# Sliding keys inside the value projections, and stacked scores for seven of eight head pairs

## The diff under test

The 192 columns of the sliding keys join the value units, so tiles 3 to 7 of the value projection are 192 columns wider and the two `kw` units with their 96 matmuls are gone; ScalarE copies the new columns out, TensorE transposes them (10 blocks), and they are split from there. For pairs 1 to 7 the score operands are laid on 128 rows: the 96 rows of the high half of the query with a third (32 rows) of its low half below, against the high half of the keys with the same third below; then high query and another third against low keys and that third. The last third is done by four matmuls of 32 rows, each on its own rows of the array and its own bank. The copies to the other partitions are made by 18 + 7 DMAs of the sync queue inside the chip. Pair 0 stays as it was. The order of the scores changes (selected and sliding of one head together), the queries are turned earlier, and one gain row is loaded later. The diff, cut:

```diff
-VALUE_COLUMNS = [*span(C_VS, NG * DV), *span(C_VW, NG * DV), *span(C_NGATE, 3 * NH)]
-VS_W, VW_AT, GATE_AT, VALUE_W = NG * DV, NG * DV, 2 * NG * DV, len(VALUE_COLUMNS)
+VALUE_COLUMNS = [*span(C_VS, NG * DV), *span(C_VW, NG * DV), *span(C_KW, DK), *span(C_KW + DK, DK), *span(C_NGATE, 3 * NH)]
+VS_W, VW_AT, KW_AT, GATE_AT, VALUE_W = NG * DV, NG * DV, 2 * NG * DV, 2 * NG * DV + NG * DK, len(VALUE_COLUMNS)
...
-    U.add("kw", "w_in", [(every, span(C_KW + g * DK, DK)) for g in range(NG)])
...
-        K.kw_hi, K.kw_lo = K.pair("kw", [DK, NG, WKEYS + NB], z + 31)
+        K.kw_hi, K.kw_lo = K.pair("kw", [P, NG, WKEYS + NB], z + 31)
...
-        K.ks_hi, K.ks_lo = K.pair("ks_split", [DK, NG, SEQ], h)
-        K.q_hi, K.q_lo = K.pair("nq_split", [DK, NH, P], h + 16)
-        self.early = K.place("v_early", [P, self.FIRST * P], F32, z + 44.5)
+        K.ks_hi, K.ks_lo = K.place("ks_hi", [P, NG, SEQ], F32R, h), K.place("ks_lo", [P, NG, SEQ], F32R, z + 42.25)
+        K.k_rest = K.place("k_rest", [P, NG, HALF], F32R, z + 50.25)
+        K.q_hi, K.q_both = K.pair("nq_stack", [P, NH, P], h + 16)
+        K.q_rest, K.q_lo = K.place("nq_rest", [P, NH, P], F32R, h + 8), K.place("nq_lo", [DK, NH, P], F32R, h + 56)
...
+                    if t >= self.FIRST and dst is not self.window_values[t - self.FIRST]:
+                        nc.scalar.activation(self.kw[:, t - self.FIRST, :], K.ps[:, t, KW_AT:KW_AT + NG * DK], ACT.Copy, scale=K.rstd[:, t:t + 1])\
+                            .then_inc(self.kw_out, 1)
...
+                    pe.wait_ge(self.kw_low, t - self.KW_BANK[0] + 1)
                 for k in range(NK):
-                    m = project(u, K.ps[:, 2 * n + h, :], P, halves[h], k)
+                    m = project(u, K.ps[:, t, :], P, halves[h], k)
                 m.then_inc(self.half0 if h == 0 else S.used, 1)
-
-        def window_keys(g, u):
-            pe.wait_ge(S.low_made, u + 1)
-            for h in range(2):
-                toks = slice(SEQ - WKEYS + self.KW_COLS[h].start, SEQ - WKEYS + self.KW_COLS[h].stop)
-                for k in range(NK):
-                    m = project(u, self.kw_bank(g, h), DK, toks, k)
-            m.then_inc(S.used, 1)
+            if n == 0:
+                pe.wait_ge(self.kw_out, WT)
+                pe.wait_ge(self.v_low, self.done[PAST])
+                for part in range(NG + 1):
+                    for g, t in [(part, t) for t in range(HB)] if part < NG else [(g, HB) for g in range(NG)]:
+                        bank, at = (self.KW_BANK[g], t * P) if part < NG else (self.LAST_BANK, g * P)
+                        m = nc.tensor.transpose(K.ps[0:DK, bank, at:at + P], self.kw[:, t, g * DK:(g + 1) * DK], K.ident[:])
+                    m.then_inc(self.kw_turned, 1)
...
-SCORES = [(0, SEL), (1, SEL), (0, WIN), (1, WIN)]
+SCORES = [(0, SEL), (0, WIN), (1, SEL), (1, WIN)]
+THIRD = P - DK
...
-PE_FIRST = "S2 u0 S0 S3 u1 S1 u2".split()
-DVE_FIRST = "B2 B0 B3 w0 B1 w1".split()
-ACT_FIRST = "w0 X2 X0 w1 X3 X1 e2".split()
-PE_ROUND = "S0 t0 t1 u0 S1 t2 a0 a1 t3 S2 a2 t4 u1 t5 a3 a4 t6 u2 S3 a5 a6".split()
-DVE_ROUND = "B0 l0 l1 B1 l2 w0 l3 l4 B2 w1 l5 l6 B3 w2 g0".split()
-ACT_ROUND = "w0 h0 h1 X0 z0 h2 z1 h3 e0 h4 w1 e1 X1 h5 h6 w2 X2 e2 f0 X3".split()
+PE_FIRST = "S0 S1 C0 u0 S2 S3 u1 u2".split()
+DVE_FIRST = "B0 B1 C0 w0 B2 B3 w1".split()
+ACT_FIRST = "X0 C0 w0 X1 X2 w1 X3 e2".split()
...
+PE_ROUND = "t0 t1 S0 S1 u0 t2 a0 t3 a1 S2 S3 t4 a2 u1 t5 a3 a4 t6 u2 a5 a6".split()
...
+STACKED = [16 * (4 + 4 + 7 + 3), 16 * 7]
+PLAIN_PAIRS = 1
...
+        copy = lambda g, dst, src: sp.dma_start(dst.bitcast(F32), src.bitcast(F32)).then_inc(K.stacked[g], 16)
+
+        def stack_keys(hi, lo, cols):
+            copy(0, hi[DK:P, :, cols], hi[THIRD:2 * THIRD, :, cols])
+            copy(0, lo[DK:P, :, cols], hi[0:THIRD, :, cols])
+
+        def stack_queries(g):
+            heads = slice(g * NH // NG, (g + 1) * NH // NG)
+            copy(g, K.q_hi[DK:P, heads, :], K.q_lo[THIRD:2 * THIRD, heads, :])
+            copy(g, K.q_both[0:DK, heads, :], K.q_hi[0:DK, heads, :])
+            copy(g, K.q_both[DK:P, heads, :], K.q_lo[0:THIRD, heads, :])
+            for r in range(4):
+                copy(g, K.q_rest[THIRD * r:THIRD * (r + 1), heads, :], K.q_lo[2 * THIRD:DK, heads, :])
+
+        keys_third = slice(2 * THIRD, DK)
+        chunks = [K.ks_hi[keys_third, :, halves[0]], K.ks_hi[keys_third, :, halves[1]],
+                  K.kw_hi[keys_third, :, 0:HALF], K.kw_hi[keys_third, :, HALF:WKEYS]]
+        sp.wait_ge(K.kw_low, NG + 1)
+        stack_keys(K.kw_hi, K.kw_lo, slice(0, WKEYS))
+        sp.wait_ge(K.kv_ks_high, NG)
+        stack_keys(K.ks_hi, K.ks_lo, slice(0, SEQ))
+        for r in (0, 1):
+            copy(0, K.k_rest[THIRD * r:THIRD * (r + 1), :, :], chunks[r])
         sp.wait_ge(K.cmp_hidden, 1)
-        for name, dst, done in (("dwin", self.dwin, self.d_win), ("dcmp", self.dcmp, self.d_win), ("dsel", self.dsel, self.d_sel)):
+        for name, dst, done in (("dsel", self.dsel, self.d_sel), ("dwin", self.dwin, self.d_win), ("dcmp", self.dcmp, self.d_win)):
             a, b = CONST_AT[name]
             sp.dma_start(dst[:], self.A["consts"][:, a:b]).then_inc(done, 16)
-        sp.wait_ge(K.kv_mapped, 2)
-        sp.wait_ge(K.kw_low, 2 * NG)
+        for r in (2, 3):
+            copy(0, K.k_rest[THIRD * r:THIRD * (r + 1), :, 0:chunks[r].shape[-1]], chunks[r])
+        S.load(sp, S.U.at[GATES[0]] + S.STAGES + 3)
+        sp.wait_ge(K.kv_q_low, NG)
+        stack_queries(0)
+        sp.wait_ge(K.kv_low, 1)
+        stack_keys(K.kw_hi, K.kw_lo, slice(WKEYS, self.WC))
+        copy(0, K.k_rest[3 * THIRD:P, :, WKEYS - HALF:self.WC - HALF], K.kw_hi[keys_third, :, WKEYS:self.WC])
         sp.dma_start(K.gn_row[:], self.A["ret_gn_g"][0].partition_broadcast(P)).then_inc(self.gn_landed, 16)
+        sp.wait_ge(K.kv_q_low, 2 * NG)
+        stack_queries(1)
...
+        K.post_load(sp)
...
-                q = (K.q_hi[:, 2 * pair + hh, :], K.q_lo[:, 2 * pair + hh, :])
-                above_zero(pe, self.b_win if br == WIN else self.b_sel, 2 * pair + hh)
+                    pe.wait_ge(K.kv_q_low, NG if br == SEL else 2 * NG)
+                head = 2 * pair + hh
+                above_zero(pe, self.b_win if br == WIN else self.b_sel, head)
                 out, k_hi, k_lo, keys = (self.ps_win, K.kw_hi, K.kw_lo, self.WC) if br == WIN else (self.ps_sel, K.ks_hi, K.ks_lo, SEQ)
-                for a in range(0, keys, HALF):
-                    b = min(keys, a + HALF)
-                    m = mm3(nc, out[:, a:b], q, (k_hi[:, g, a:b], k_lo[:, g, a:b]), True, True)
-                m.then_inc(self.s_win if br == WIN else self.s_sel, 1)
+                chunks = [slice(a, min(keys, a + HALF)) for a in range(0, keys, HALF)]
+                if pair < PLAIN_PAIRS:
+                    q = (K.q_hi[0:DK, head, :], K.q_lo[:, head, :])
+                    for c in chunks:
+                        m = mm3(nc, out[:, c], q, (k_hi[0:DK, g, c], k_lo[0:DK, g, c]), True, True)
+                    m.then_inc(self.s_win if br == WIN else self.s_sel, 1)
+                else:
+                    pe.wait_ge(K.stacked[g], STACKED[g])
+                    for c in chunks:
+                        nc.tensor.matmul(out[:, c], K.q_hi[:, head, :], k_hi[:, g, c], start=True, stop=False)
+                        nc.tensor.matmul(out[:, c], K.q_both[:, head, :], k_lo[:, g, c], start=False, stop=False)
+                    if br == WIN:
+                        for r, (dst, c) in enumerate([(self.ps_sel, halves[0]), (self.ps_sel, halves[1]),
+                                                      (self.ps_win, chunks[0]), (self.ps_win, chunks[1])]):
+                            rows = slice(THIRD * r, THIRD * (r + 1))
+                            m = nc.tensor.matmul(dst[:, c], K.q_rest[rows, head, :], K.k_rest[rows, g, 0:c.stop - c.start], start=False, stop=True)
+                            if r % 2:
+                                m.then_inc(self.s_sel if r == 1 else self.s_win, 1)
```

More of the change, by code:

```diff
@@ L787 @@
     FIRST = NT - WT
-    KW_COLS = (slice(0, WKEYS // 2), slice(WKEYS // 2, WKEYS))
-    HID_K, HID_V, MAP_K, MAP_V = 4, 5, 7, 4
+    KW_BANK, LAST_BANK = (5, 6), 7
+    HID_K, HID_V, MAP_K, MAP_V = 4, 5, 6, 4
+    Q_BANK = (2, 3, 0, 1)
     HPB = 4
@@ L813, in __init__ @@
         self.pe_k, self.pe_v = K.place("pe_k", [DK, CMP_LEN], F32, x + 30.5), K.place("pe_v", [P, CMP_LEN // 2], F32, x + 30.75)
-        K.ks_hi, K.ks_lo = K.pair("ks_split", [DK, NG, SEQ], h)
-        K.q_hi, K.q_lo = K.pair("nq_split", [DK, NH, P], h + 16)
-        self.early = K.place("v_early", [P, self.FIRST * P], F32, z + 44.5)
+        K.ks_hi, K.ks_lo = K.place("ks_hi", [P, NG, SEQ], F32R, h), K.place("ks_lo", [P, NG, SEQ], F32R, z + 42.25)
+        K.k_rest = K.place("k_rest", [P, NG, HALF], F32R, z + 50.25)
+        K.q_hi, K.q_both = K.pair("nq_stack", [P, NH, P], h + 16)
```

(127 more changed lines are left out.)

37 lines of the change are left out of this document (19 added, 18 removed).

## The computation

```python
s_c = jnp.einsum('bghtd,bgnd->bghtn', qg, k_cmp) * scale
s_s = jnp.einsum('bghtd,bgtkd->bghtk', qg, k_g) * scale
s_w = jnp.einsum('bghtd,bgkd->bghtk', qg, k_win) * scale
```

## Baseline

| what | value |
|---|---|
| time, median | 494.99 us |
| the profiled execution: its time, span of its slowest core | 494.98 us, 492.9 us |
| TensorE (PE) busy | 479.2 us, 97% |
| VectorE (DVE) busy | 337.0 us, 68% |
| ScalarE (ACT) busy | 315.1 us, 64% |
| GpSimd busy | 68.6 us, 14% |
| granted TensorE clock | 1.0 throughout |
| DMA share, 160 to 225 us (keys) | 0.08 to 0.46 |
| DMA share, 375 to 475 us (feed-forward) | 0.98 to 1.01 |

### Profiler output for the unedited kernel

One profiled execution on the slowest core, in us unless ns is written; L12 is line 12 of the kernel. 1 busy time (PEld: TensorE's weight loads), 2 busy tenths in 40 slices (PEclk: granted clock), 3 DMA queues, 4 the chain that ended last, 5 costly groups with the idle time before them and its releaser, 6 DMA issues.

```text
span 492.9 us, 7082 instructions; the slowest of 8 cores (489.2 to 492.9 us)
## 1 busy us (share of the span) xinstructions
PE 479.2 (97%) x2592; PEld 407.4 (83%) x2592; DVE 337.0 (68%) x494; ACT 315.1 (64%) x491; POOL 68.6 (14%) x99
## 2 busy tenths in 40 slices
PE   8899999999999999999999999999999999999997
PEld 7788788898789888898788878888887778888866
DVE  2732744347671834415788897878899989999996
ACT  3764544346652501106898988989877888787885
POOL 0003300100003000000841541233301000000011
PEclk9999999999999999999999999999999999999999
DMA  7997000297984411020732233856319999999991
GB/s 191 330 332 221 2 1 1 80 294 210 298 244 179 161 43 44 1 73 0 241 132 98 88 128 110 225 233 213 123 47 298 329 337 341 311 330 335 338 323 47
DMA packets 27810, 90.34 MB, mean 183 GB/s; under 512 B 3872, under 2 KB 4512, under 8 KB 27680
## 3 DMA queue, kind: packets, MB, share of 16 engines
q1 hardware_dynamic: 27632, 89.88, 56.6%
q10 hardware_dynamic: 144, 0.00, 0.0%
HBM read 89.35 MB, written 0.52 MB: 182 GB/s over the span
## 4 chain that ended last, share of the span: by engine, by line
PE 79%; DMA 7%; DVE 6%; ACT 4%; issue 2%; POOL 1%; SPq 0%; DVEq 0%; ACTq 0%
PE ps L315 22%; PE ps L317 22%; PE ps L316 22%; DMA stage<-in_weights 5%; PE ps L1458 4%; PE ps L1470 2%; PE ps L1471 2%; DVE w_lo L304 2%; DMA x_turned<-in_x_t 2%; PE ps L1095 1%; ACT w_hi L296 1%; DVE probs_t_lo L1393 1%; DVE kz L547 1%; POOL kz_lo L443 1%; ACT probs_t_hi L1345 0%
## 5 line engine op out<-in xcount | busy, mean ns | idle before, releaser
L296 ACT ACTIVATE w_hi<-stage 128x1024 fp32r<-128x1024 f32 (+2 forms) x147 | 150.8, 1039 | 72.2 <-PE ps L317 55.6
L304 DVE TENSOR_TENSOR w_lo<-stage,w_hi 128x1024 fp32r<-128x1024 f32 (+2 forms) x147 | 175.1, 1215 | 26.6 <-ACT w_hi L296 24.0
L315 PE MATMUL ps<-w_hi,h_hi 128*128 128x512 f32 (+2 forms) x152 | 56.1, 369 | 2.5 <-DVE h_lo L511 1.5
L316 PE MATMUL ps<-w_lo,h_hi 128*128 128x512 f32 (+2 forms) x152 | 55.2, 363 | 0.0
L317 PE MATMUL ps<-w_hi,h_lo 128*128 128x512 f32 (+2 forms) x152 | 55.1, 363 | 0.0
L315 PE MATMUL ps<-w_hi,own_t_hi 128*128 128x512 f32 (+1 forms) x128 | 49.0, 383 | 0.5 <-DVE own_t_lo L1606 0.3
L317 PE MATMUL ps<-w_hi,own_t_lo 128*128 128x512 f32 (+1 forms) x128 | 48.2, 377 | 0.0
L316 PE MATMUL ps<-w_lo,own_t_hi 128*128 128x512 f32 (+1 forms) x128 | 48.2, 376 | 0.0
L1393 DVE TENSOR_TENSOR probs_t_lo<-ps,probs_t_hi 128x512 fp32r<-128x512 f32 x56 | 37.0, 686 | 7.0 <-ACT probs_t_hi L1345 6.4
L1345 ACT ACTIVATE probs_t_hi<-ps 128x512 fp32r<-128x512 f32 x56 | 32.4, 595 | 12.3 <-PE ps L1458 6.2
L1333 ACT ACTIVATE probs<-probs,least 128x640 f32<-128x640 f32 (+2 forms) x48 | 36.8, 770 | 1.9 <-DVE least L1385 1.9
(11 more groups left out here) (237 smaller groups left out, 986.5 us busy)
## 6 DMA issues: line engine op xcount, KB each, us to landing
stage<-in_weights SPq DMA_DIRECT2D x139, 512.0 KB, 14.9
x_rows<-in_x SPq DMA_DIRECT2D x8, 512.0 KB, 14.4
x_turned<-in_x_t SPq DMA_DIRECT2D x7, 512.0 KB, 11.7
stage<-in_weights SPq DMA_DIRECT2D x4, 304.0 KB, 4.8
w1k<-in_w_k SPq DMA_DIRECT2D x1, 1152.0 KB, 9.0
stage<-in_weights SPq DMA_DIRECT2D x2, 384.0 KB, 8.5
x_turned<-in_x_t SPq DMA_DIRECT2D x2, 256.0 KB, 4.6
stage<-in_weights SPq DMA_DIRECT2D x2, 256.0 KB, 6.0
```

The source lines that it names most:

```text
L296: self.nc.scalar.activation(self.hi[u % self.PAIRS][:, 0:self.U.width(u)], self.stage(u), ACT.Copy)\
L304: self.nc.vector.tensor_tensor(self.lo[u % self.PAIRS][:, 0:w], self.stage(u), self.hi[u % self.PAIRS][:, 0:w].bitcast(F32), ALU.subtract)\
L315: nc.tensor.matmul(out, a[0], b[0], start=start, stop=False)
L316: nc.tensor.matmul(out, a[0], b[1], start=False, stop=False)
```

## A guess before measuring

TensorE was taken to bound the kernel, busy 15.42 of 15.42 us in a round. Scores 4.2 us plus sliding keys 2.4 us minus copies 1.0 us gave 5.6 us, so 489.4 us, 8 times in 10 between 484.5 and 494.5 us.

## On the chip

About level: a run takes 0.46% more time than it did.

The changed kernel takes 497.63 us (median of 23 runs, 494.85 us the lowest) against 494.78 us (22 runs, 493.74 us the lowest). The ratio is 1.0046, with a 95% interval from 1.0028 to 1.0064, so it is slower, by about 2.3 us by the ratio.

A forecast was written before the change was run, and what follows sets the result against it.

The forecast's parts named there:

- the allowance of 1 us for the copies: Second round of attention: it waits for stacked operands, sent through 25 DMAs behind the last splits; 1 us lost.
- The way to the other side: 32-row matmuls run one after the other with gaps, copies hold the second round 4 us; scores gain nothing, 497 us.
- The scores: Attention scores: stacked passes save 0.38 us per head, 5.3 us over 14 heads; waits keep a fifth, 4.2 us remain.
- the four 32-row matmuls: Last third of each head's scores: between 0.23 us side by side and 0.78 us in sequence; 0.4 us taken with starts.
- The sliding keys: Value projections: 96 removed matmuls were 13.7 us, wider ones cost 10.3 us, ten transposes about 1 us; 2.4 us less.
- shifted only: Feed-forward part: its saturated loads begin when attention ends, so they start earlier by the same amount and keep the gain.

## Review

### Why the prediction was wrong

The prediction was 489.4 us, 484.5 to 494.5 us, a gain of 5.6 us. The kernel took 497.63 us, 2.3 us more than before by the ratio, so the forecast had the wrong direction, and the time lies above the range.

**The main cause** is the second round of attention. Its stacked operands are made by ten copies between partitions that can only start when the low halves of the queries exist, and that queue in full DMA engines behind 1.5 MB of weight loads. On the eight cores TensorE waited 3.5 to 5.9 us for the last of them, 4.7 us on average, and its granted clock was 0.50 for 3 to 7 us around the end of the wait. With two pairs of heads left plain and the gain row of the retention norm, which stood behind the copies, loaded ahead of them, attention took 129.5 us instead of 134.5 us, and the mean span of a core fell from 491.8 to 487.0 us, with all the copies still made (490.7 us before the change). Neither edit does it alone: the plain pair alone gave 489.3 us, the row ahead of the copies alone 494.0 us. These 4.8 us turned a gain into a loss.

**The step that failed** is the allowance of 1 us for the copies (25 DMAs behind the last splits, "the second round waits for them; I allow 1 us"). It cost attention 5 us (134.5 against 129.5 us). The prediction saw the right wait and gave no working for its size: the last copy, of only 16 KB, landed 13 us after the first was issued (229.25 to 242.44 us on one core), while the first round was over at 239.1 us. It left out the low clock after the wait. It also saw only one thing behind the copies. The gain row of the retention norm was behind them too: with two plain pairs alone TensorE waited 3.2 to 5.0 us for the work behind that row instead, and the mean span fell by 2.5 us only. The way to the other side that the prediction named, 497 us, had the copies right (4 us) and the rest wrong: the 32-row matmuls do overlap, and the scores do gain.

**The scores gained less than predicted.** Per head, the four 32-row matmuls were put at 0.4 us with their starts. They took 0.43 us, and the step from the 128-row shape to theirs 0.11 us more, so 0.54 us. By the prediction's own sum that makes 0.24 us less per head, 0.48 us less per round, and not 0.76 us. Measured are 0.46 us: a steady round takes 14.88 us with stacking and 15.34 us without it, where it took 15.42 us before the change; that is 0.08 us less with plain scores in the new order. And not all rounds are bound by TensorE: in the fourth it waits 0.5 to 0.6 us for the low half of the probabilities from VectorE, and the round takes 16.1 us with stacking and without. The whole of attention took 131.1 us with plain scores, 0.5 us more than before the change, and 129.5 us with six stacked pairs and nothing in the way, a gain of 1.6 us where 4.2 us were predicted for seven.

**The sliding keys gained more.** Predicted were 2.4 us; with the stacking taken out, attention started 3.6 us earlier (228.41 against 232.05 us) and the kernel took 490.88 us against 493.77 us, one run each. A column cost 0.45 ns as predicted. Of the rest, 0.99 us was a wait of TensorE for the low queries ahead of the first score, which is gone because the queries are now turned earlier; the diff showed this, and the sum left it out.

**The stretch behind attention did not keep the gain as it was.** The prediction took it as shifted only. One gain row of 0.5 MB is now loaded just when the saturated weight stream begins, and on five of the eight cores TensorE waits longer at the end of that stream. Without this load the stretch took 127.8 us again instead of 128.8 us, and with two plain pairs 127.7 us instead of 129.0 us.

Added up for the profiled executions: 4.5 us won before attention, 3.9 us lost in it, 1.0 us lost behind it, so 0.4 us lost in all. On the mean core of all runs the loss is 1.1 us. The measured 2.3 us of the slowest core come with the wider spread, 2.4 us from core to core and run to run against 0.9 us. Part of that spread comes with the late gain row: without it the spread was 1.7 us, and 1.5 instead of 2.7 us with two plain pairs. It stayed at 2.4 us when only the wait for the copies was taken away (22 cores), and without the copies and the late row it was 1.2 us. What sets the rest is not settled.

Two things stay open. The three weight loads that stand right ahead of the copies are more than half of the bytes in front of the last copy; no run moved them, so their share of the wait is not known. And stacking has not paid in any run: the kernel with plain scores throughout and the one with six stacked pairs and the row ahead of the copies both have a mean span of 487.0 us, the latter with the late gain row still in it.

### What to carry to other kernels

When operands are copied between partitions by DMA, add up all the bytes that stand ahead of the last copy, the weight loads too, and hold the time to move them against the moment of first use; the time to issue the copies alone says too little, for the last copy here was issued 2.3 us earlier in one kernel than in another and landed 4.4 us later. List everything that stands behind the copies in the same queue. A short wait that is the same program on eight cores is paid at its longest. Keep small loads out of the moment when a saturated stream starts.

### What the hardware showed that was not expected

- Four 32-row matmuls on four row groups, 1728 columns together, took 0.43 us, where full passes of the same columns take 0.78 us. 0.11 us more came with the change into that shape.
- After 3.5 us without work on TensorE the granted clock of core 1 was 0.50 for about 6 us, and on the other cores for 3 to 7 us; in the same stretch without the wait it was 1.00. After a wait of 2.3 us on one core it stayed at 1.00, after waits of 6.4 to 9.6 us it was 0.50 for 7 to 10 us. The Trainium skill, "TensorE: Matmul & The Clock Gate", section "What's actually happening", says that the clock is gated to half when the engine has been idle and is given back by activity; these runs agree, with 0.50 and 1.00.
- A 0.5 MB row broadcast to 128 partitions, put ahead of the ten copies, delayed the last of them by 3.5 us; issued behind them, it took 8.01 us to land on one core, where before the change it took 4.5 to 6.2 us on four.
- The last of the ten copies moved 16 KB and took 4.1 to 8.0 us from issue to landing on the eight cores, and 8.3 to 12.3 us with the row ahead of the copies.
